# Key and value projection of a hybrid attention step: token jobs of 512, 512 and 8 columns instead of three of 344

## What was changed

The jobs of the key and value rounds cover the tokens 0 to 511, 512 to 1023 and 1024 to 1031. The number of jobs, their order, their banks and the semaphores stay; matmuls and copies take their widths from the new spans. Since the chunks in which tokens are cut still hold 344 columns, the first job of the first slab waits for two chunks and the others for three. The query round keeps its three jobs of 344.

```diff
+        SPANS = ((0, 512), (512, T), (T, TT))
+        SPAN_CHUNKS = (2, 3, 3)
+
         def att_dst(i, t, c):
-            return big[:, ds(i * (4 * TT) + (t * TT + c * CH), CH)]
+            c0, c1 = SPANS[c] if i else (c * CH, (c + 1) * CH)
+            return big[:, ds(i * (4 * TT) + (t * TT + c0), c1 - c0)]
 
         def copy_job(eng, i, j, t, c):
             g_att.wait_full(eng, i, j)
+            w = SPANS[c][1] - SPANS[c][0] if i else CH
...
-                eng.activation(att_dst(i, t, c), bank[:, j % 6, 0:CH], ACT.Copy).then_inc(g_att.free[0], 1)
+                eng.activation(att_dst(i, t, c), bank[:, j % 6, 0:w], ACT.Copy).then_inc(g_att.free[0], 1)
             else:
-                eng.tensor_copy(att_dst(i, t, c), bank[:, j % 6, 0:CH]).then_inc(g_att.free[1], 1)
+                eng.tensor_copy(att_dst(i, t, c), bank[:, j % 6, 0:w]).then_inc(g_att.free[1], 1)
...
                 if n == 4:
-                    pe.wait_ge(x_cut, c + 1)
+                    pe.wait_ge(x_cut, SPAN_CHUNKS[c])
                 g.wait_bank(pe, i, j)
+                c0, c1 = SPANS[c]
+                out = bank[:, j % 6, 0:c1 - c0]
                 for k in range(KD):
                     wh_, wl_ = att_wh[n % 2][:, k * P:(k + 1) * P], att_wl[s][:, k * P:(k + 1) * P]
-                    xh_, xl_ = att_xh[:, k, chunk(c)], att_xl[:, k, chunk(c)]
-                    pe.matmul(bank[:, j % 6, 0:CH], wh_, xh_, start=(k == 0), stop=False)
-                    pe.matmul(bank[:, j % 6, 0:CH], wh_, xl_, start=False, stop=False)
-                    mm = pe.matmul(bank[:, j % 6, 0:CH], wl_, xh_, start=False, stop=(k == KD - 1))
+                    xh_, xl_ = att_xh[:, k, c0:c1], att_xl[:, k, c0:c1]
+                    pe.matmul(out, wh_, xh_, start=(k == 0), stop=False)
+                    pe.matmul(out, wh_, xl_, start=False, stop=False)
+                    mm = pe.matmul(out, wl_, xh_, start=False, stop=(k == KD - 1))
                 mm.then_inc(g.full, 1)
```

## The program it belongs to

```python
h = rms_norm(x, norm_mix[layer]) @ w_in[e]          # x: 1032 rows x 1024, float32
qa, ka, va, qkv_b, z_b, beta_b, a_b = jnp.split(h, IN_SPLITS, axis=-1)
# qa, ka, va have 512 columns each: the query, key and value of 4 heads
...
oa = attend(qa, ka, va)
```

## The kernel as it stood

| | before |
|---|---|
| median of 3 runs | 2707.07 us (2706.66 to 2708.16) |
| the profiled execution: its span (no other time of it is on record) | 2710.2 us |
| TensorE matmul busy | 2655.9 us (98%) |
| TensorE weight load busy | 2451.0 us (90%) |
| VectorE, ScalarE, GpSimd busy | 1606.0, 1143.5, 1348.5 us |
| granted TensorE clock, 40 slices of the page | 9 (90% or more) in all |

### Profiler output for the unedited kernel

One profiled execution on the slowest core, in us unless ns is written; L12 is line 12 of the kernel. 1 busy time (PEld: TensorE's weight loads), 2 busy tenths in 40 slices (PEclk: granted clock), 3 DMA queues, 4 the chain that ended last, 5 costly groups with the idle time before them and its releaser, 6 DMA issues.

```text
span 2710.2 us, 44988 instructions
## 1 busy us (share of the span) xinstructions
PE 2655.9 (98%) x16143; PEld 2451.0 (90%) x16143; DVE 1606.0 (59%) x3273; ACT 1143.5 (42%) x1771; POOL 1348.5 (50%) x613
## 2 busy tenths in 40 slices
PE   8999999989999999999999999999999999999999
PEld 5886666679966899999999999999999999999998
DVE  4227768889977343333337885378863788634323
ACT  2228739944423343334333434344344433444433
POOL 0210025610000566667666676676866767665663
PEclk9999999999999999999999999999999999999999
DMA  5220067634584454444444444444445444444553
GB/s 181 67 95 9 17 171 224 191 94 141 152 253 145 130 147 140 138 140 135 139 140 141 139 140 125 140 145 133 139 132 144 132 142 139 134 132 140 148 155 94
DMA packets 457186, 368.87 MB, mean 136 GB/s; under 512 B 15501, under 2 KB 400114, under 8 KB 456732
## 3 DMA queue, kind: packets, MB, share of 16 engines
q1 hardware_dynamic: 444846, 347.05, 43.4%
q0 software_dynamic: 2992, 12.26, 1.5%
q10 hardware_dynamic: 9174, 7.22, 0.9%
HBM read 351.17 MB, written 17.14 MB: 136 GB/s over the span
## 4 chain that ended last, share of the span: by engine, by line
PE 67%; DVE 2%; ACT 1%; issue 1%; DMA 0%; SPq 0%; ACTq 0%; DVEq 0%
PE bank L2855 21%; PE bank L2857 21%; PE bank L2856 20%; PE bank L2347 3%; DVE tmp L2723 1%; DVE bank L3436 1%; ACT tmp L2715 1%; PE bank L2730 1%; DMA big<-in_cache_attn_v 0%; PE bank L3639 0%; PE bank L2367 0%; DVE hh L3393 0%; DVE hl L3394 0%; DVE bank L3392 0%; PE bank L1753 0%
## 5 line engine op out<-in xcount | busy, mean ns | idle before, releaser
L3314 POOL TENSOR_TENSOR wl<-wring,wh 128x1024 fp32r<-128x1024 f32 x466 | 1139.8, 2461 | 591.1 <-ACT wh L3071 590.5
L2855 PE MATMUL bank<-xh,wh 128*128 128x344 f32 x2688 | 862.2, 321 | 0.0
L2857 PE MATMUL bank<-xh,wl 128*128 128x344 f32 x2688 | 858.4, 319 | 0.0
L2856 PE MATMUL bank<-xl,wh 128*128 128x344 f32 x2688 | 856.8, 319 | 0.0
L3071 ACT ACTIVATE wh<-wring 128x1024 fp32r<-128x1024 f32 x466 | 484.3, 1055 | 767.4 <-PE bank L2857 622.4
L2855 PEld LDWEIGHTS bank<-xh,wh 128*128 128x128 f32 x2688 | 505.6, 188 | 1.5 <-POOL wl L3314 0.3
L2856 PEld LDWEIGHTS bank<-xl,wh 128*128 128x128 f32 x2688 | 504.1, 188 | 1.2
L2857 PEld LDWEIGHTS bank<-xh,wl 128*128 128x128 f32 x2688 | 505.0, 188 | 0.0
L3392 DVE TENSOR_TENSOR bank<-bank,gates_tmp 128x344 f32<-128x344 f32 x132 | 69.1, 524 | 518.4 <-PE bank L2857 430.1
L3436 DVE SCALAR_TENSOR_TENSOR bank<-big,vec,bank 128x344 f32<-128x344 f32 (+1 forms) x696 | 355.4, 576 | 0.5
L2855 PE MATMUL bank<-hh,wh 128*128 128x344 f32 x1040 | 334.3, 321 | 2.7 <-DVE hl L3394 2.7
(11 more groups left out here) (438 smaller groups left out, 3276.0 us busy)
## 6 DMA issues: line engine op xcount, KB each, us to landing
wring<-in_ffn_w_down SPq DMA_DIRECT2D x132, 512.0 KB, 3.5
wring<-in_ffn_w_gate SPq DMA_DIRECT2D x131, 512.0 KB, 3.9
wring<-in_ffn_w_up SPq DMA_DIRECT2D x131, 512.0 KB, 3.9
wring<-in_conv_w_pw SPq DMA_DIRECT2D x72, 512.0 KB, 4.1
big<-in_cache_attn_k SPq DMA_DIRECT2D x128, 256.0 KB, 3.0
big<-in_cache_attn_v SPq DMA_DIRECT2D x128, 256.0 KB, 3.0
wring<-in_w_in SPq DMA_DIRECT2D x20, 512.0 KB, 4.1
park<-res_a SPq DMA_DIRECT2D x1, 4128.0 KB, 11.2
```

Of the source, the lines that this page charges most:

```text
L2855: pe.matmul(bank_out, h, mh, start=(n == 0), stop=False)
L2856: pe.matmul(bank_out, h, ml, start=False, stop=False)
L2857: mm = pe.matmul(bank_out, l, mh, start=False, stop=(n == len(terms) - 1))
L3314: pool.tensor_tensor(wl[s % 6][:, :], raw_w[s % WQ] if raw is None else raw, wh[s % 6][:, :].bitcast(F32), ALU.subtract).then_inc(w_cut, 1)
```

## Expected

TensorE was taken to bound the stage; three steps of 228 + 228 + 113 = 569 ns replace 474, 95 ns more, 192 times, 18.2 us, all on the path. Forecast 2725 us, range 2713 to 2730 us.

## Measured

Change in run time: +0.96%.

The change makes the kernel slower. Two of its four executions took 2734.79 and 2734.83 us against a median of 2707.61 us, and the ratio on record is 1.0096 (95% interval 1.0080 to 1.0113). The other two, of 4454.80 and 7964.94 us, were in a far slower state of unknown cause and are left out. A second series of the same kernel, further down, gave 2737.36 us (2733.48 to 2744.03) against 2707.98 us, with a ratio of 1.0116 (1.0100 to 1.0133). So the cost is 27 to 29 us.

What follows compares the result with a forecast made beforehand.

Steps and rivals of the forecast that it cites:

- split weights step like plain float32 ones: Key and value stage, 8-column matmuls: about the same 113 ns step as float32 matmuls of 8 columns, loads 188 against 192 ns.
- The way to the other side: Same stage: split operands load faster than float32, wide matmuls take 213 ns, short step under 45 ns; about 2707 us.
- The wide matmul: Key and value jobs: a matmul of 512 columns takes 228 ns, or 235 at 1.1 cycles a column.
- The sum: Per feature step and product: 228 + 228 + 113 = 569 ns in place of 474; 192 times, 18.2 us more.
- the one that priced all matmuls at the full clock of 2.4 GHz: Key and value stage: matmuls run without a gap at 2.4 GHz, 88.9 to 180 us; step times were derived from this.
- The waits: First slab's jobs: token parts ready at 84.5 and 89.6 us, TensorE there at 88.9 and about 94, so neither waits.

## Looking back

### Why the prediction was right on the direction and too low in its size

**The main cause: each step of 8 columns lasts as long as the weight load behind it.** The last job of each slab (128 output features) makes 24 steps of 8 columns, 192 in all. Such a step takes about 112 ns, while 8 columns cost under 4 ns as part of a wide job, at some 0.44 ns a column. With the same matmuls spread so that the clock held, the kernel took 2728.08 us, 20.0 us more than before the change; with all but eight of the short matmuls left out it took 2706.65 us, about as much as before. Of the 27 to 29 us that the change cost, about 20 are these steps and 6 to 9 a fall of the clock that comes with them, told below. That the step is set by the load and not by its columns is shown by jobs of 512, 420 and 100 columns, where 100 columns stepped at the same 112 ns, and by float32 matmuls of one column near the end of the kernel before, which stepped at 112 ns with 128 columns of weights and at 78 ns with 88. The Trainium skill, in "TensorE: Matmul & The Clock Gate", section "LDWEIGHTS (loading the stationary operand)", gives a load as its columns divided by 1.2, in ns, from which I estimate 107 ns for 128 columns; the measured step of 112 ns agrees within some 5 ns, though the records of the loads, which overlap one another, last 188 ns.

**The forecast that split weights step like plain float32 ones held.** The prediction took the 113 ns of the float32 matmuls of 8 columns in a later stage; measured were 112 ns. The way to the other side, a load so short that the three jobs again sum to the old time, is out: it asked for a short step of under 45 ns.

**The wide matmul was set a little too low.** The sum had 228 ns for a matmul of 512 columns, with 235 as the other bound; 46 steps of the changed kernel between 89.15 and 99.84 us give 232.4 ns. Two wide steps and one short one make 577 ns against 474, 103 ns more instead of 95, or 19.7 us over the 192 instead of 18.2. The kernel with the short matmuls spread confirms it with its 20.0 us. Up to here the forecast was right: its 2725 us stands for about 2728.

**The step that failed is the one that priced all matmuls at the full clock of 2.4 GHz.** It read the clock from the stage before the change, where it was 1.00, and kept it for a stage with other matmuls. In the changed stage the granted clock fell to half with several of the eight short jobs, in their last part or up to 1.5 us behind them, for 3 us and more each time. It cost 9.1 us in one profiled execution and 5.7 us in another, and lifted the kernel from about 2728 to between 2733 and 2744 us, above the forecast range, which ended at 2730 and had no term for the clock. A row of 24 matmuls of 8 columns lasts 2.60 us, and TensorE is busy in the records all the time; but in each step of 112 ns only 8 columns pass. Spread behind wide ones the same short matmuls left the clock at 1.00. Rows with 100 columns a step left it at 1.00 too, in the one execution profiled; another took 10 us more than its fellows, at a lower mean clock, so falls with such rows are not excluded. Rows of 8 columns added to the kernel before, at 2732.19 us, brought two falls with them, without a single matmul of 512 columns. So the fall belongs to the row of steps of 8 columns. The Trainium skill, in "TensorE: Matmul & The Clock Gate", section "HAM oscillation — how this bites in real kernels", ties such falls to gaps in which TensorE is idle; in this stage there was no gap, and the falls came all the same, so here the measurement goes further than the Trainium skill. Why some rows bring a fall and others not was not settled.

**The waits were judged rightly.** The prediction held that the longer waits for cut tokens cost nothing. The first wide job started at 88.7 us, no later than before, although it now waits for two chunks of tokens, and no wait ended idle time of TensorE in the stage.

### What to carry to other kernels

With weights of its own for every matmul, no step in these jobs was shorter than the load of the next 128 columns of weights, here 112 ns. By the steps of the wide matmuls, some 5 ns and 0.44 ns a column, that is the time of about 240 columns, an estimate from (112 - 5) / 0.44; no width between 100 and 344 was run. So split a free axis into pieces that all lie above that and let no remainder become a job of its own; three of 344 beat 512, 512 and 8 by 20 us at the full clock. If a narrow remainder can't be avoided, put its matmuls between wide ones: that saved no load here, but it kept the clock.

### What was not expected of the hardware

The granted clock can fall while TensorE has no idle time, with a row of 24 matmuls of 8 columns. In the two profiled executions of the change five of the nine falls began in the last part of a row, where the short step went from 0.11 to 0.21 us, and four about 1.4 us behind a row, in the wide matmuls, whose step went from 0.23 to 0.43 us. Which rows bring one changes from execution to execution of one kernel, and makes its times scatter: over 10.6 us, against 2.0 us with the short matmuls spread.

The step of a wide matmul grew almost in proportion to its columns, 158 ns for 344, 192 for 420 and 232 for 512, about 0.44 ns a column with only some 5 ns that don't depend on them.
